# Order of the halo's gates, of one halo tile's load and of the cache passing in an eight-core encoder layer

**Profiler page.** One profiled execution on the slowest core, in us unless ns is written; L12 is line 12 of the kernel. 1 busy time (PEld: TensorE's weight loads), 2 busy tenths in 40 slices (PEclk: granted clock), 3 DMA queues, 4 the chain that ended last, 5 costly groups with the idle time before them and its releaser, 6 DMA issues.

```text
span 1120.0 us, 20970 instructions; the slowest of 8 cores (1113.9 to 1120.0 us)
## 1 busy us (share of the span) xinstructions
PE 1015.2 (91%) x6876; PEld 521.4 (47%) x6876; DVE 584.2 (52%) x926; ACT 678.2 (61%) x1515; POOL 88.2 (8%) x150
## 2 busy tenths in 40 slices
PE   3899867997899799999899989999998999999996
PEld 1355634543455345444446544444464544444442
DVE  4453888724626663543624787167457753372004
ACT  4666677743678845653466886556568772665334
POOL 1101100110001010001000000000000000000000
PEclk9999969998899999999999999999999999999998
DMA  9999988799799839969993333537982334268431
GB/s 200 208 234 118 140 178 191 161 185 227 153 198 206 254 74 242 248 199 215 319 297 122 114 114 117 203 110 243 283 279 88 113 120 168 109 199 289 153 111 75
DMA packets 58536, 203.16 MB, mean 181 GB/s; under 512 B 10370, under 2 KB 13232, under 8 KB 45216
## 3 DMA queue, kind: packets, MB, share of 16 engines
q0 software_dynamic: 38208, 145.94, 52.1%
q1 hardware_dynamic: 20224, 55.90, 16.6%
HBM read 190.10 MB, written 49.48 MB: 214 GB/s over the span
## 4 chain that ended last, share of the span: by engine, by line
PE 69%; ACT 9%; DVE 7%; issue 7%; DMA 6%; SPq 2%; ACTq 0%; DVEq 0%; POOL 0%; POOLq 0%
PE p_PB L899 20%; PE p_PB L1155 15%; PE p_PA L905 10%; PE p_PA L899 10%; PE p_PA L1055 2%; DMA s_ring<-wts 2%; PE p_PA L1018 2%; PE p_PA L1155 2%; PE p_PT L954 2%; SPq L1928 2%; DMA kout<-s_tC 1%; ACT s_P L1323 1%; PE p_PA L1035 1%; PE p_PB L905 1%; DMA s_U<-s_ustage 1%
## 5 line engine op out<-in xcount | busy, mean ns | idle before, releaser
L899 PE MATMUL p_PB<-s_hnB,s_ring 128*128 128x512 bf16 x1024 | 238.4, 387 | 4.8 <-DVE s_acc L1834 3.4
L1155 PE MATMUL p_PB<-s_ring,s_hid 128*128 128x512 bf16 x896 | 209.2, 383 | 2.6 <-ACT s_hid L1463 1.7
L899 PEld LDWEIGHTS p_PB<-s_hnB,s_ring 128*128 128x128 bf16 x1024 | 100.4, 99 | 121.5 <-issue 14.3
L1461 ACT ACTIVATE s_tCB<-p_PB 128x512 f32<-128x512 f32 (+1 forms) x160 | 82.2, 514 | 87.9 <-PE p_PB L899 84.2
L1155 PEld LDWEIGHTS p_PB<-s_ring,s_hid 128*128 128x128 bf16 x896 | 86.6, 99 | 100.9 <-issue 8.0
L899 PE MATMUL p_PA<-s_UV,s_ring 128*128 128x512 bf16 x544 | 124.2, 386 | 4.7 <-DMA s_ring<-wts 1.8
L905 PE MATMUL p_PA<-s_ring,s_mixT 128*128 128x512 bf16 x512 | 115.1, 380 | 2.3 <-DVE s_xt L1813 1.3
L1834 DVE TENSOR_TENSOR s_acc<-s_acc,p_PB 128x512 f32<-128x512 f32 x84 | 56.9, 683 | 114.8 <-PE p_PB L1155 114.8
L1463 ACT ACTIVATE s_hid<-s_tCB 128x512 bf16<-128x512 f32 x128 | 80.6, 630 | 12.3 <-ACT s_tCB L1461 0.8
L2021 POOL DMA_DIRECT2D s_ring<-copies x76 | 40.2, 529 | 585.9 <-PE p_PB L899 207.9
L899 PEld LDWEIGHTS p_PA<-s_UV,s_ring 128*128 128x128 bf16 x544 | 53.3, 99 | 68.9 <-issue 9.8
(11 more groups left out here) (245 smaller groups left out, 1402.1 us busy)
## 6 DMA issues: line engine op xcount, KB each, us to landing
s_ring<-copies POOLq DMA_DIRECT2D x76, 1024.0 KB, 7.4
s_ring<-wts POOLq DMA_DIRECT2D x34, 1024.0 KB, 22.4
copies<-s_ring POOLq DMA_DIRECT2D x27, 1024.0 KB, 20.4
s_xt<-xh SPq DMA_DIRECT2D x16, 512.0 KB, 12.2
y<-s_acc SPq DMA_DIRECT2D x14, 512.0 KB, 6.1
s_xs<-xh SPq DMA_DIRECT2D x12, 512.0 KB, 7.6
s_gbc<-gpost SPq DMA_DIRECT2D x12, 512.0 KB, 11.7
y<-s_xt SPq DMA_DIRECT2D x12, 512.0 KB, 3.9
```

The source lines that it names most:

```text
L899: m = mm(out[:, 0:n], lhsT=w[:, kc, oc * 128:(oc + 1) * 128], rhs=src[:, kc, c0:c0 + n], start=(kc == 0), stop=(kc == 7))
L1155: m = mm(out[0:r, :], lhsT=hidden(g)[:, (8 * c + kc) % 12, ti * 128:ti * 128 + r], rhs=w[:, kc, :], start=(kc == 0 and (c == 0 or not whol ...
L1461: activation(out=tCB[:, 0:n], in_=PB.of["up", g, c, j][:, 0:n], func=AF.Relu).then_inc(*up("relu", g, c, j))
```

**Starting point.**

| what | before |
| --- | --- |
| median of 3 executions, us | 1125.59 |
| the three executions, us | 1125.59, 1170.27, 1124.09 |
| the profiled execution's own time, us | 1121.13 |
| its span, slowest core, us | 1120.0 |
| spans of the 8 cores, us | 1113.9 to 1120.0 |
| mean granted TensorE clock of the cores | 0.965 to 0.971 |
| TensorE busy with matmuls, us | 1015.2 (91%) |
| VectorE busy, us | 584.2 (52%) |
| ScalarE busy, us | 678.2 (61%) |

**Reference program.**

```python
def layer(xp, xs):
    q, k, v, ga, gb = split(rms_norm(xp, g_mix_pre) @ w_in)      # 1024 -> 5 x 512
    u = ga * sigmoid(gb)
    a = band_attn(q, k, v, rel_bias)                             # chunks c-8..c of 64 frames
    c = silu(group_layer_norm(depthwise_conv(u, width=31) + b_dw))
    xp = xp + rms_norm(concat(rms_norm(a), rms_norm(c)) @ w_out, g_mix_post)
    xp = xp + rms_norm(mem_attn(rms_norm(xp), mk, mv), g_mem_post)
    xp = xp + rms_norm(square(relu(rms_norm(xp) @ w_up)) @ w_down, g_ffn_post)
    # the same for xs, with k, v and u behind cache rows; the updated caches are returned:
    s_attn_k = concat(cache_attn_k, k)[:, 16:]                   # 496 old rows and 16 new ones
    s_attn_v, s_conv = ...                                       # likewise
```

**Change tried.** The halo's gates, its border copies and the sixteen spreading transfers come behind the first group's queries and ahead of its keys and values in the main list, so in every engine's order. The first of the four halo tiles to be loaded (tile 3, the last of the rows) waits for the weight block `ga` in place of `q`, which is the next one. The copy of the old cache rows to the outputs moves from behind the first group's memory attention to the beginning of group 3's attention. The table of turns is written anew for all engines; here are the starts of TensorE's and the whole of SyncE's.

```diff
--- before.py
+++ after.py
@@ -316,17 +316,17 @@
     only = lambda g, *names: [x for x in in_proj([g]) if x[0] in names]
     steps += [("px", EARLY, ti) for ti in range(4)] + [("hx", HALO, ti) for ti in HALO_TILES]
     steps += [("more",), ("ebl", 3), ("ebl", 4)] + [("lm", "m", mt) for mt in range(2)]
-    steps += only(0, "gb", "ga", "q", "k", "v", "v1")
+    steps += only(0, "gb", "ga", "q") + only(HALO, "gb", "ga", "ush", "ust", "usp") + only(0, "k", "v", "v1")
     for g, tiles, w in ((EARLY, range(4), 0), (SAMPLE, range(1), 0), (HALO, HALO_TILES, 0), ("m", range(2), 3)):
         rest = [("nt", g, ti, w) for ti in tiles]
         for n, ti in enumerate(tiles):
             steps += [("na", g, ti, w)] + ([rest.pop(0)] if n else [])
         steps += rest
     steps += [("ebd", 3), ("eb", 3), ("ebd", 4), ("eb", 4), ("ebm",), ("cc",), ("wdl",), ("rows",)]
-    steps += only(HALO, "gb", "ga", "ush", "ust", "usp") + only(HALO, "k") + only(HALO, "v", "v1")
+    steps += only(HALO, "k") + only(HALO, "v", "v1")
     steps += only(SAMPLE, "gb", "ga", "u32", "q", "k", "kt", "v", "vt", "uo")
     steps += [("ckT", t) for t in range(4)] + [("cmT", mt) for mt in range(2)] + [("cuT",)]
-    steps += attention_and_conv(0) + mixer_tail([0, SAMPLE]) + memory_attention([0, SAMPLE]) + [("pass",)]
+    steps += attention_and_conv(0) + mixer_tail([0, SAMPLE]) + memory_attention([0, SAMPLE])
     for g in range(1, 4):
         finish = ends(g - 2) if g >= 2 else []
         if finish:
@@ -336,6 +336,8 @@
             steps += [x]
             if finish and n % 4 == 3:
                 steps += finish.pop(0)
+        if g == 3:
+            steps += [("pass",)]
         steps += [("xl", g, ti) for ti in range(4)] + attention_and_conv(g) + mixer_tail([g]) + memory_attention([g])
...
 TURNS = {
-    "PE": [(4, 8), (0, 23), (4, 3), (0, 2), (4, 2), (0, 2), (4, 3), (0, 1), (4, 2), (3, 8), (4, 3), (0, 3), (4, 2),
-           (0, 3), (4, 2), (0, 2), (4, 1), (5, 3), (0, 1), (5, 4), (0, 2), (5, 4), (0, 2), (5, 5), (0, 14), (5, 3),
-           (0, 1), (4, 3), (5, 6), (0, 8), (5, 1), (0, 1), (5, 1), (0, 9), (5, 1), (1, 2), (0, 3), (5, 1), (1, 1),
-           (0, 1), (1, 1), (0, 1), (5, 1), (0, 2), (1, 2), (5, 1), (1, 1), (0, 2), (4, 1), (1, 1), (0, 1), (1, 1),
-           (0, 2), (3, 3), (1, 2), (3, 1), (1, 2), (3, 1), (0, 2), (1, 1), (0, 6), (1, 3), (0, 1), (1, 2), (3, 3),
-           (0, 13), (3, 1), (0, 1), (1, 10), (0, 1), (1, 1), (0, 9), (3, 2), (0, 1), (3, 1), (0, 3), (3, 4), (0, 14),
...
+    "PE": [(4, 8), (0, 23), (4, 3), (0, 2), (4, 2), (0, 2), (4, 3), (0, 1), (4, 2), (3, 8), (4, 3), (5, 2), (0, 1),
+           (5, 3), (4, 2), (5, 2), (0, 1), (5, 2), (0, 1), (4, 2), (0, 1), (4, 1), (0, 1), (5, 2), (0, 3), (5, 5),
+           (0, 2), (4, 3), (5, 3), (0, 1), (5, 6), (0, 6), (5, 1), (0, 1), (5, 1), (0, 1), (5, 1), (0, 1), (5, 1),
+           (0, 2), (5, 1), (1, 2), (0, 2), (5, 1), (0, 2), (1, 2), (0, 13), (1, 2), (0, 5), (1, 1), (0, 2), (1, 2),
+           (0, 3), (4, 1), (0, 2), (1, 2), (0, 1), (1, 1), (0, 2), (3, 3), (1, 1), (3, 1), (1, 1), (0, 2), (3, 1),
+           (0, 3), (1, 2), (0, 1), (1, 1), (0, 2), (1, 1), (0, 2), (1, 1), (0, 3), (3, 3), (0, 11), (3, 1), (0, 3),
+           (1, 11), (0, 2), (3, 2), (0, 5), (3, 1), (0, 2), (3, 1), (0, 2), (3, 3), (0, 7), (3, 1), (0, 10), (1, 10),
...
-    "SP": [(0, 52), (5, 24), (0, 11), (3, 16), (0, 83), (3, 7), (0, 193), (2, 3), (0, 34), (2, 11), (0, 57), (2, 2),
-           (0, 50), (2, 3), (0, 18), (2, 6), (0, 5), (2, 2), (0, 3), (2, 2), (0, 114), (2, 22)],
...
+    "SP": [(0, 20), (5, 24), (0, 43), (3, 16), (0, 83), (3, 7), (0, 192), (2, 3), (0, 34), (2, 11), (0, 57), (2, 2),
+           (0, 50), (2, 3), (0, 18), (2, 3), (0, 5), (2, 2), (0, 1), (2, 1), (0, 2), (2, 2), (0, 2), (2, 2), (0, 113),
+           (2, 22)],
 }
...
 
             def hx(g, ti):
 
-                n, turn = SLOT[0, "q"]
+                n, turn = SLOT[0, "ga" if ti == HALO_TILES[0] else "q"]
                 sp.wait_ge(ring_sem[n], 16 * (turn + 1))
                 if ti in HALO_TILES[2:]:
                     sp.wait_ge(*at("nx", EARLY, HALO_TILES.index(ti) - 2, 0))

```

More of the change, by code:

```diff
@@ L372 @@
 TURNS = {
[35 rows of a table removed]
-    "ACT": [(4, 9), (0, 21), (4, 1), (0, 1), (4, 2), (0, 1), (4, 5), (0, 1), (3, 4), (4, 7), (0, 12), (5, 3), (0, 1),
[27 rows of a table removed]
[36 rows of a table added]
+    "ACT": [(4, 9), (0, 21), (4, 1), (0, 1), (4, 2), (0, 1), (4, 5), (0, 1), (4, 2), (3, 4), (4, 5), (5, 2), (0, 5),
[28 rows of a table added]
            (3, 9), (0, 3), (3, 1), (0, 3), (3, 2), (0, 7), (4, 4), (0, 4), (4, 4), (2, 8), (3, 9), (2, 3), (3, 4),
            (2, 2), (3, 51), (2, 9)],
-    "DVE": [(0, 7), (4, 11), (0, 18), (4, 2), (0, 2), (4, 4), (0, 1), (4, 1), (3, 6), (4, 1), (3, 1), (4, 1), (3, 1),
[30 rows of a table removed]
+    "DVE": [(0, 7), (4, 11), (0, 18), (4, 2), (0, 2), (4, 4), (0, 1), (4, 2), (3, 6), (4, 1), (3, 2), (4, 2), (5, 6),
[31 rows of a table added]
 }
```

**Effect.** The edit cost 0.54% of the run time.

| what | before | after |
| --- | --- | --- |
| median, us, over 20 executions of each in turn | 1123.95 | 1128.24 |
| lowest, us | 1119.23 | 1125.81 |
| spans of the 8 cores in the profiled execution, us | 1113.9 to 1120.0 | 1115.4 to 1124.6 |
| TensorE busy with matmuls, us | 1015.2 | 1016.9 |

The change makes the kernel slower by half a per cent: ratio 1.0054, 95% interval 1.0037 to 1.0070.

The account below looks back on a forecast made before the run. Before 200 us it took weight loads, then TensorE, as the bound, VectorE close behind. A 5.7 us wait gone plus 5 us of clock, less 2 us, gave about 9 us net: from near 1125 to 1116 us, range 1105 to 1129 us.

Parts of the forecast that it names:

- VectorE's slab work: Before 200 us: moves from the crowded stretch into the emptier one before it, so attention and convolution tail meet less congestion.
- a wait of 5.7 us: Between 120 and 160 us: TensorE's single wait for VectorE's s_a, 5.73 us, counted as gone.
- 5 us of TensorE work at the lower clock: Granted clock of 140 to 160 us is 0.54; 5 us of TensorE work there counted as given back.
- about 20 us earlier: Convolution's first matmuls, at 108.78 us before, expected about 20 us earlier with the halo's gates moved ahead.
- the late cache passing: Copy of old cache rows to the outputs, moved later: the prediction counted nothing for it.
- 2 us lost at the start: Kernel start: the halo's tile now shares the transfers with the weights, counted as a loss of 2 us.
- This should reach the end: Whole kernel: TensorE, busy for 91% of the span, has little slack afterwards, so the about 9 us net should reach the end.
- The strongest way to the other side: VectorE's total before the tail unchanged, long wait and low clock only move, halo's tile delays queries' weights: about 1129 us.

**Why the prediction was wrong.**

- The main cause of the slower time: the first score matmul of group 0's attention starts later, at 120.2 against 110.9 us in the median of the eight cores, and the attention takes as long as before. So its last score comes 8.7 us later and the first matmul of the memory attention behind it 7.0 us later (250.5 against 243.5 us). The kernel took 1128.24 against 1123.95 us, ratio 1.0054.
- The step that failed is that VectorE's slab work, moved out of the crowded stretch, would let attention and the convolution's tail meet less congestion, so that a wait of 5.7 us would go and 5 us of TensorE work at the lower clock would come back. The slab work did move ahead: VectorE's work between the first and the last score fell from 60.6 to 55.8 us (medians of the cores). The stretch did not get shorter: 72.9 us before, 72.6 us after. TensorE had 2 us less to do in it (40.5 and 38.5 us, columns of the matmuls at full clock) and was idle for 19.0 us before and 19.6 us after, while its mean granted clock fell from 0.86 to 0.84 (medians of the cores). So neither the idle time nor the low clock was given back. Eight projection matmuls that took 3.45 us at the lower clock before still took 3.62 us, where the same form took 1.89 us soon after. The windows of this stretch, on the slowest core of the kernel before and then of the one after (with the windows from 60 to 100 us of the kernel before, for a point below):

```profile
109.78:184.97 75.19, 55.13 (x541) 34.30 (x539) 60.70 (x129) 52.93 (x127) 8.48 (x12) 0.84 0.90 161
60.00:80.00 20.00, 20.00 (x160) 10.70 (x159) 11.61 (x18) 11.15 (x29) 0.00 (x0) 1.00 1.03 269
80.00:100.00 20.00, 18.39 (x228) 10.87 (x227) 10.07 (x26) 14.86 (x42) 3.25 (x4) 1.00 0.67 89
```

```profile
118.46:191.30 72.84, 53.24 (x481) 31.57 (x478) 56.06 (x121) 51.43 (x125) 5.12 (x8) 0.84 0.74 162
```

- The wait of 5.7 us was not for slab work. VectorE of the kernel before, core 7, ahead of the `s_a` that TensorE waits for (L1682 makes slabs, L1728 to L1758 are the convolution's tail, L1660 writes `s_a`):

```profile
129.05 1.43 DVE L1682 TENSOR_TENSOR s_slab<-s_same,s_wph 128x576 int32<-128x576 int32 x2 [0.23 <-PE p_PA L1055]
...
134.30 0.69 DVE L1728 TENSOR_REDUCE s_st_c<-s_UV 128x8 f32<-128x512 f32 x1 [0.52 <-ACT s_xs L1355]
...
144.28 0.69 DVE L1758 TENSOR_TENSOR s_UV<-s_UV,s_xs 128x512 f32<-128x512 f32 x1
...
145.90 0.42 DVE L1660 TENSOR_TENSOR s_a<-p_PA,s_st_a 128x256 f32<-128x256 f32 x1 [0.17 <-DVE s_st_a L1647]
```

  The last slab is done at 130.5 us, VectorE is even idle for short times behind it, and from 134.30 us it works through the normalisation of the convolution's tail until the attention's turn comes. Taking slabs away does not shorten that work. In the kernel after, TensorE's wait near this place is for ScalarE's exponentials of the sample (`s_W4s`), 3.29 us on every core and 2.28 us on core 6 soon after, and ScalarE has the same tail in front of them. ScalarE of core 6 (L1375 to L1381 are the tail, L1328 the exponentials):

```profile
143.27 0.63 ACT L1375 ACTIVATE s_xs<-s_UV 128x512 f32<-128x512 f32 x1 [0.93 <-DVE s_UV L1757]
...
144.80 0.63 ACT L1381 ACTIVATE s_xs<-s_xs 128x512 f32<-128x512 f32 x1
...
145.81 0.22 ACT L1328 ACTIVATE s_W4s<-p_PA 128x64 bf16<-128x64 f32 x1
```

  Over the stretch the waits for `s_a` fell from 6.0 us to nothing, and those for `s_W4s` and `s_P` rose from 2.1 and 7.4 to 5.6 and 9.2 us (means of the cores). That the tail's place in the two lists bounds the whole stretch fits these traces and is argued, not shown: no kernel with the tail elsewhere was run.
- The convolution was said to start about 20 us earlier. It started 12.5 us earlier on the profiled cores.
- Where the later start comes from: of the 9.3 us, 3.8 us are work that was moved ahead of the first score (eight of the sixteen convolution groups in place of two, and the transpositions of the sample's other caches; the matmuls ahead of it take 78.6 against 74.8 us by their columns at full clock). The other 5.5 us are time in which TensorE stood, or ran below full clock. Some 4 us of it are there by 100 us (medians, counted the same way), where the small projections of halo and sample now stand in a row: between 60 and 80 us TensorE worked for 20.00 us before and 15.22 us after, at a clock of 0.84. In exchange a little less is lost between 80 and 100 us, where these projections stood before, between value projections (18.39 us of work before, 18.91 us after). This split is a count from the traces. No single move inside this part of the order won the loss back, so what each share is worth in the end is not shown.
- That the order up to the memory attention costs was shown by joining the two kernels there: the changed order up to group 0's memory attention with the old rest took 1.0094 of the kernel before (1.0055 to 1.0133), the old order up to there with the changed rest 0.9945 (0.9927 to 0.9964). The prediction counted nothing for the late cache passing and named no effect of the new turns behind this point; together they gave back those 0.55%. Which of the two does it wasn't tried.
- A cost that the prediction didn't see: the rows `bdwb`, `lng` and `lnb` of the convolution's tail were issued from 96.71 us on, behind the sixteen spreading transfers, in place of 69.92 us. In the changed kernel VectorE waited for the last of them on six of the eight cores, up to 7.72 us, with the changed order up to the memory attention alone up to 12.49 us, and up to 14.71 us in the changed kernel with the halo's last gate taken earlier by ScalarE, for another time on each core. With these loads alone put back ahead, the wait was gone on all cores, and the ratio was 1.0032 in place of 1.0054, with overlapping intervals; TensorE's idle time between 60 and 80 us grew meanwhile, and the first score came 2.9 us later still. The Trainium skill, page "DMA: Bandwidth & Descriptors", section "Queues, rings and completion order", says that a DMA engine takes turns between its queues, packet by packet. The turns themselves no run here shows; the traces show these loads taking 0.43 to 1.60 us each to issue on the slowest core of the changed kernel while a weight block of 1 MB was loaded through the other queue, and landing 3.2 to 10.3 us later there and 11.7 to 19.3 us later on the slowest of the changed order up to the memory attention alone. The Trainium skill, page "Perfetto Trace Analysis", section "Tensor Engine Instruction (MATMUL, LD_WEIGHTS)", says that "ACT/DVE/GPSIMD are strict FIFO"; the slabs, which followed only behind the late eviction, agree.
- The halo's tile was counted as 2 us lost at the start. In this order of the rest it is a gain: with its old wait the kernel took 1.0101 of the kernel before, against 1.0054 with the new one. A large part of that difference came through the three rows, which then landed later still: VectorE waited for `lnb` on all eight cores, for 4.7 to 10.5 us.
- "This should reach the end" held only in part, and for a loss. At the memory attention the median core is 7.0 us behind; from there to the end of its span it is 867.9 us in place of 873.1 us. The median core's span over the 20 executions is 1119.8 us, the slowest's 1127.1 us; in the executions of the kernel before that were measured beside the experiments they are 1116.8 to 1117.6 us and 1122.8 to 1124.2 us.
- The strongest way to the other side was named as 1129 us, the long wait and the low clock only moving, and the queries' weights delayed by the halo's tile. The time came to 1128.24 us. The wait and the clock did only move; the tile was no part of it, and the later start of the attention, which is the main cause, is not in it. That the time lies inside the stated range of 1105 to 1129 us, and so near this price, is in part luck.

**What to carry to other kernels.**

Before a stage is pulled ahead, find out which stage of those around it has a length that doesn't depend on the others' load. Here it was the attention: its first score came 9.3 us later and its last 8.7 us later. Before a wait is counted as gone, read what the awaited engine did in front of it; here it was the tail, not the work that was moved. A stage compared by windows of equal time can look better while it is late: compare its first and last instruction. When transfers that wait for their input (here the spreading) are moved ahead in a queue that issues in order, the loads that come to stand behind them are issued late (here 27 us later); list them and see who needs them first.

**What the runs showed of the hardware.**

The landing of one and the same load differs widely between the cores of one execution: `lnb` landed 8.5 to 14.1 us after its issue on the eight cores of the changed kernel, and 6.6 to 19.3 us with the changed order up to the memory attention alone. In the kernel before it took 13.7 to 16.7 us, but was issued 27 us earlier, and nothing waited for it. Such a spread reaches the end only in part. With the changed order up to the memory attention alone, the core that waited 12.49 us came last to the memory attention (263.2 us, the median is 251.0 us) and was last at the end. In the changed kernel the core that came there last, at 256.3 us, ended at 1123.4 us, and the one that ended last, at 1124.6 us, had been there at 248.6 us, among the first.
